# A 14th ring slot in place of two buffers for high parts, and four gathers for five

### What does this kernel compute?

```python
D_MODEL, SEQ, D_FF, N_EXPERTS, TOP_K = 1024, 256, 2816, 8, 2
def swiglu(h, w_gate, w_up, w_down):
    return (jax.nn.silu(h @ w_gate) * (h @ w_up)) @ w_down

def moe_swiglu(h, router_w, w_gate, w_up, w_down):
    logits = (h @ router_w).astype(f32)
    top_val, top_idx = lax.top_k(logits, TOP_K)
    top_w = jax.nn.softmax(top_val, axis=-1)
    gates = jnp.sum(jax.nn.one_hot(top_idx, N_EXPERTS, dtype=f32) * top_w[..., None], axis=-2)
    y = jnp.zeros_like(h)
    for e in range(N_EXPERTS):
        y = y + gates[..., e:e + 1].astype(h.dtype) * swiglu(h, w_gate[e], w_up[e], w_down[e])
    return y
```

### What was edited?

The ring gets a 14th slot while the experts run. It lies over two buffers more of `w_hi`, so that two are left for high parts (`E_HIGHS`). Four gathers take the place of five: each now serves one large and one small position, at positions 0, 3 and 5 after the first. Fewer high parts are made before the route is known (`EARLY`), the add-backs in the last position are made later (`BACK`), five matmuls that nobody reads stand at the start of layer 0, and the matmuls that keep TensorE busy during the choice of experts have another shape.

```diff
--- before.py
+++ after.py
@@ -39,7 +39,7 @@
 PIECE = UNIT // 2
 RING = 12
 HIGHS, LOWS = 6, 3
-E_RING, E_HIGHS = 13, 4
+E_RING, E_HIGHS = 14, 2
 
 
 IN_BLOCKS = [(0, 512), (512, 256), (768, 512), (1280, 512), (1792, 512)]
@@ -110,9 +110,9 @@
 RANKED = [(list(FIXED_AT) + SORTED_AT).index(p) for p in range(POSITIONS)]
 
 
-GATHERS = [((0, 0), (2, 1)), ((1, 0),), ((4, 0), (3, 1)), ((6, 0), (5, 1)), ((7, 0),)]
-GATHER_IN = {0: 1, 2: 2, 4: 3, 6: 4}
-INFO_IN = {0: 0, 1: 1, 3: 2, 5: 3, 7: 4}
+GATHERS = [((0, 0), (2, 1)), ((1, 0), (3, 1)), ((4, 0), (5, 1)), ((7, 0), (6, 1))]
+GATHER_IN = {0: 1, 3: 2, 5: 3}
+INFO_IN = {0: 0, 1: 1, 4: 2, 6: 3}
 HALF_OF = {0: 0, 2: 1, 3: 0, 5: 1, 6: 0}
 N_GATHERS = len(GATHERS)
 GATHER_OF = {p: g for g, who in enumerate(GATHERS) for p, _ in who}
@@ -129,14 +129,14 @@
 TURNED = {17: 0, 18: 1, 33: 2, 34: 3, 45: 4, 46: 5}
 PICK_TURN = 20
 
-EARLY = 3
+EARLY = 1
 
 
 WARM_COPY, WARM_CHOICE, WARM_MARK = 2, 10, 5
 
 
 
-START_BUSY = 7
+START_BUSY, HOLD_BUSY = 7, 5
 
 
 PROB_TURN, RET_TURN, ATT_OUT, RET_OUT, YR_TURN = 13, 14, 15, 17, 20
@@ -166,7 +166,7 @@
 FULL_KEY = COUNT_SCALE * P + 8
 SMALL_KEY = COUNT_SCALE * SLOTS_S + 8
 LAST = N_EXPERTS - 1
-BACK = {10: 0, 18: 1, 26: 2, 34: 3}
+BACK = {18: 0, 25: 1, 33: 2, 40: 3}
 
 
 def constants():
@@ -276,7 +276,7 @@
         raw_base = nc.sbuf_base
         raw = sb("raw", [P, RING, UNIT])
         w_hi = sb("w_hi", [P, HIGHS, PIECE], F32R)
-        raw_last = nc.alloc_sbuf_tensor_at("raw_last", [P, UNIT], F32, offset=raw_base + 4 * RING * UNIT)
+        raw_last = nc.alloc_sbuf_tensor_at("raw_last", [P, E_RING - RING, UNIT], F32, offset=raw_base + 4 * RING * UNIT)
         w_lo = sb("w_lo", [P, LOWS, PIECE], F32R)
         x_sb = sb("x_sb", [P, TT, D_MODEL])
         aT_hi = sb("aT_hi", [P, DK, SEQ], F32R)
@@ -536,7 +536,7 @@
         for u, (kind, _, _) in enumerate(front):
             front_total[u % RING] += landed_by(kind)
             front_landed.append(front_total[u % RING])
-        slot_order = [(FRONT_UNITS + n) % RING for n in range(RING)] + [RING]
+        slot_order = [(FRONT_UNITS + n) % RING for n in range(RING)] + list(range(RING, E_RING))
         e_slot = [[slot_order[(FFN_UNITS * s + m) % E_RING] for m in range(FFN_UNITS)] for s in range(POSITIONS)]
         e_landed, e_total = [[] for _ in range(POSITIONS)], [0] * E_RING
         for s in range(POSITIONS):
@@ -556,7 +556,7 @@
             return raw_slot(slot)[:, half * PIECE:(half + 1) * PIECE]
 
         def raw_slot(slot):
-            return raw[:, slot, :] if slot < RING else raw_last[:]
+            return raw[:, slot, :] if slot < RING else raw_last[:, slot - RING, :]
 
         def expert_high(s, q):
 
@@ -666,7 +666,7 @@
                     s_old, m_old = s - 1, m - E_RING + FFN_UNITS
                 elif r > 0:
                     r, s_old, m_old = r - 1, LAST, FFN_UNITS - 1
-                elif m == RING:
+                elif m >= RING:
                     sp.wait_ge(piece_used, FRONT_PIECES)
                     return
                 else:
@@ -1546,6 +1546,8 @@
                         mark_slots(place_of, r, GATHER_IN[s])
                     if s in GATHER_IN and q in (58, 60):
                         gather_low(r, GATHER_IN[s], (q - 58) // 2)
+                    if s in INFO_IN and q < 2:
+                        gather_low(r, INFO_IN[s], 2 + q)
                     if q in UP_S:
                         c = UP_S[q]
                         dve.wait_ge(small_used, small_pieces(r, s) + (q + 1))
@@ -1653,6 +1655,9 @@
             first = 0
             for layer in range(DEPTH):
                 turn_h(2 * layer)
+                if layer == 0:
+                    for again in range(HOLD_BUSY):
+                        mm(psum[:, 4, 0:P], ident, ident, True, True)
                 for s in range(MIX_PIECES):
                     if s < IN_PIECES:
                         b = IN_UNIT_BLOCK[s // 2]
@@ -1839,6 +1844,18 @@
                 for again in range(count):
                     mm(bank(6 + again % 2), aT_hi[:, 0, 0:P], aT_lo[:, 0:2, :].rearrange("p k t -> p (k t)"), True, True)
 
+            def busy_tiles(count):
+                tokens, moving = aT_hi[:, 0, 0:64].bitcast(F32), aT_lo[:, 0:2, :].rearrange("p k t -> p (k t)").bitcast(F32)
+                for again in range(1):
+                    for h in range(2):
+                        mm(psum[64 * h:64 * h + 64, 6, :], tokens, moving, True, True)
+                for again in range(count // 2):
+                    for j in range(4):
+                        mm(psum[32 * j:32 * j + 32, 7, 0:SEQ], tokens[:, 0:32], moving[:, 0:SEQ], True, True)
+                for again in range(1):
+                    for h in range(2):
+                        mm(psum[64 * h:64 * h + 64, 6, :], tokens, moving, True, True)
+
             pe.wait_ge(rw_landed, 16)
             for k in range(DK):
                 pe.wait_ge((rT_act, rT_vec)[k // 2 % 2], 2 * (k // 4) + k % 2 + 1)
@@ -1850,7 +1867,7 @@
                 ins = pe.matmul(psum[:, 5, 256 + t * N_EXPERTS:256 + (t + 1) * N_EXPERTS], logits_T[:, t * P:(t + 1) * P],
                                 ident[0:N_EXPERTS, 0:N_EXPERTS], is_transpose=True, start=True, stop=True, skip_group_check=True)
             ins.then_inc(logits_done, 1)
-            keep_busy(WARM_CHOICE)
+            busy_tiles(WARM_CHOICE)
 
             pe.wait_ge(c_landed, 16)
             pe.wait_ge(mask_made, 1)
@@ -1959,6 +1976,9 @@
                     weights = raw_piece(slot, q % 2)
                     if q in (0, 2, 4, 6):
                         pe.wait_ge(g_small, copied(r, GATHER_OF[s]) + (q // 2 + 1))
+                    if s in INFO_IN and HAS_BIG[INFO_IN[s]] and q in (0, 8):
+                        pe.wait_ge(g_hi, highs(r, INFO_IN[s]) + (2 if q == 0 else 4))
+                        pe.wait_ge(g_lo, highs(r, INFO_IN[s]) + (2 if q == 0 else 4))
                     if q == 32:
 
                         pe.wait_ge(e_gate, chunks(r, s) + 1)
```

### Where does the old version spend its time?

One profiled execution on the slowest core, in us unless ns is written; L12 is line 12 of the kernel. 1 busy time (PEld: TensorE's weight loads), 2 busy tenths in 40 slices (PEclk: granted clock), 3 DMA queues, 4 the chain that ended last, 5 costly groups with the idle time before them and its releaser, 6 DMA issues.

```text
span 1092.4 us, 15687 instructions
## 1 busy us (share of the span) xinstructions
PE 1063.2 (97%) x5449; PEld 806.2 (74%) x5449; DVE 703.1 (64%) x863; ACT 611.8 (56%) x784; POOL 30.6 (3%) x41
## 2 busy tenths in 40 slices
PE   8999999999999999999999999999999999999994
PEld 6887888888788768884458888886548888888341
DVE  5877555554677699971049988994019998996111
ACT  6745544443563378761048778883018888885002
POOL 1200000000001000000000000000000000000000
PEclk9999999999999999999999999999999999999998
DMA  9974669556454449989999999999999999999993
GB/s 338 365 244 154 193 193 337 179 181 194 150 178 158 165 157 379 355 319 361 414 410 406 413 408 408 408 411 406 406 412 410 403 414 410 385 416 408 399 414 156
DMA packets 115375, 352.72 MB, mean 323 GB/s; under 512 B 7380, under 2 KB 36276, under 8 KB 107040
## 3 DMA queue, kind: packets, MB, share of 16 engines
q1 hardware_dynamic: 112752, 341.16, 82.3%
q0 software_dynamic: 2144, 9.92, 2.5%
q10 hardware_dynamic: 400, 0.63, 0.2%
HBM read 348.36 MB, written 8.78 MB: 327 GB/s over the span
## 4 chain that ended last, share of the span: by engine, by line
PE 84%; DMA 8%; DVE 3%; issue 1%; ACT 1%; SPq 1%; ACTq 0%; DVEq 0%; POOLq 0%
PE psum L1598 81%; DMA raw<-in_exp_w_gate 4%; PE psum L1595 4%; DMA raw<-in_exp_w_down 2%; SPq L710 1%; DVE w_lo L584 1%; DMA scratch<-oe,row_e 1%; DMA bucket_sb<-const_buckets 1%; DMA back<-scratch 1%; DVE prob L1261 1%; DVE w_lo L607 0%; ACT w_hi L600 0%; DVE x_sb L1164 0%; DVE aT_lo L1151 0%; ACT aT_hi L1011 0%
## 5 line engine op out<-in xcount | busy, mean ns | idle before, releaser
L607 DVE TENSOR_TENSOR w_lo<-raw,w_hi 128x1024 fp32r<-128x1024 f32 x306 | 363.1, 1221 | 65.7 <-ACT w_hi L600 42.4
L600 ACT ACTIVATE w_hi<-raw 128x1024 fp32r<-128x1024 f32 x306 | 318.4, 1060 | 91.4 <-PE psum L1598 59.8
L1598 PE MATMUL psum<-w_hi,aT_hi 128*128 128x512 f32 (+1 forms) x900 | 335.9, 378 | 8.1 <-ACT w_hi L600 3.4
L1598 PE MATMUL psum<-w_hi,aT_lo 128*128 128x512 f32 (+1 forms) x900 | 331.0, 373 | 0.0
L1598 PE MATMUL psum<-w_lo,aT_hi 128*128 128x512 f32 (+1 forms) x900 | 241.1, 373 | 0.3 <-DVE w_lo L607 0.2
L1598 PEld LDWEIGHTS psum<-w_hi,aT_hi 128*128 128x128 f32 x900 | 169.9, 189 | 40.3 <-ACT w_hi L600 5.2
L1598 PEld LDWEIGHTS psum<-w_hi,aT_lo 128*128 128x128 f32 x900 | 169.9, 189 | 28.4
L1598 PEld LDWEIGHTS psum<-w_lo,aT_hi 128*128 128x128 f32 x900 | 161.5, 189 | 32.0 <-DVE w_lo L607 1.5
L575 ACT ACTIVATE w_hi<-raw 128x1024 fp32r<-128x1024 f32 x118 | 124.0, 1059 | 88.7 <-PE psum L1598 85.3
L584 DVE TENSOR_TENSOR w_lo<-raw,w_hi 128x1024 fp32r<-128x1024 f32 x118 | 145.2, 1239 | 44.1 <-PE psum L1598 43.1
L1598 PE MATMUL psum<-raw,aS 128*64 128x512 f32 (+3 forms) x578 | 111.4, 535 | 0.0
(11 more groups left out here) (237 smaller groups left out, 799.9 us busy)
## 6 DMA issues: line engine op xcount, KB each, us to landing
raw<-in_exp_w_down SPq DMA_DIRECT2D x80, 1024.0 KB, 17.8
raw<-in_exp_w_up SPq DMA_DIRECT2D x60, 1024.0 KB, 18.6
raw<-in_exp_w_gate SPq DMA_DIRECT2D x59, 1024.0 KB, 18.4
raw<-in_exp_w_up SPq DMA_DIRECT2D x24, 768.0 KB, 9.8
raw<-in_w_in SPq DMA_DIRECT2D x17, 1024.0 KB, 6.5
raw<-in_exp_w_gate SPq DMA_DIRECT2D x21, 768.0 KB, 10.4
raw<-in_ffn_w_gate SPq DMA_DIRECT2D x22, 512.0 KB, 4.0
raw<-in_ffn_w_up SPq DMA_DIRECT2D x22, 512.0 KB, 5.2
```

The lines of the kernel that those rows point to most:

```text
L600: nc.scalar.activation(expert_high(s, q), raw_piece(slot, q % 2), ACT.Copy).then_inc(hi_made, 1)
L607: eng.tensor_tensor(w_lo[:, q % LOWS, :], raw_piece(e_slot[s][q // 2], q % 2), expert_high(s, q).bitcast(F32), ALU.subtract).then_inc(lo_v ...
L1598: return pe.matmul(dst, a, b, start=start, stop=stop, skip_group_check=True)
```

### How fast was the old version?

| | before |
|---|---|
| time, median of 3 runs | 1094.36 us (1092.77 to 1095.69) |
| profiled execution | 1094.27 us, its span 1092.4 us |
| PE busy | 1063.2 us (97%) |
| VectorE busy | 703.1 us (64%) |
| ScalarE busy | 611.8 us (56%) |
| DMA, whole span | 352.72 MB, mean 323 GB/s |
| granted clock, mean | 0.993 |

### Did it help?

Change in run time: +8.0%.

The changed kernel takes 1182.89 us (median of four runs, 1181.45 to 1184.01) against 1094.42 us for the kernel before on the same chip: 88.5 us or 8.0% longer, ratio 1.0796 with a 95% interval of 1.0771 to 1.0821. Its profiled span is 1179.6 us against 1092.4, 87.2 us more, and the mean granted clock is 0.994 against 0.993.

The account below looks back on a forecast made before the run. Large experts were taken as set by TensorE, small ones by DMA; two buffers would put large ones in a copy loop. Some 95 us lost, about 20 and 5 back, written as net +66: 1160 us, range 1120 to 1190.

Parts of the forecast that it names:

- a loop of 3.1 us for two pieces would replace TensorE's 1.36 us per piece: Large experts, two buffers: copy and subtraction loop gives 1.55 us per piece, 12.5 us more per large expert.
- gate, up and turn work would add 6 to 8 us to each large expert: Large experts: with no buffered lead, this ScalarE and VectorE work falls into the loop, 6 to 8 us more.
- five large experts would cost about 95 us: Each large expert goes from 93 to about 112 us, so five cost some 95 us more.
- about 25 us would come back: Savings against the loss: about 20 us from small experts' vanished weight waits, about 5 us from one gather fewer.
- The forecast's sum: Net of the large experts' loss and what comes back: about +66 us, giving 1160 us.
- the small experts' waits for weights: Three small experts: these waits vanish since DMA now runs ahead, estimated 20 us back.
- a gather fewer: Among the experts: one gather is dropped, about 5 us back.
- the later add-backs would move little: Later add-backs, named together with the dummy matmuls: both move little; no size given.
- one slot more might decide, with the loop overlapping: Other side: loop overlaps better, DMA sets the end, slot gives 2.5 us; about 1088 us; faster by over 0.3%: 0.07.

### Why was the prediction right, and where a term was off?

**The main cause.** With the buffers for high parts (the float32r copies of weight pieces) cut from four to two, ScalarE's copy, VectorE's subtraction and TensorE's two products with the low part became one loop that sets the pace: 3.14 us for two pieces, 1.57 each, where TensorE needs 1.36. Together with other work of the same engines that now falls into the loop, this made the five large experts' positions 94.0 us longer; the three small ones gave 8.6 back. With four buffers and 13 slots in the weight ring put back, and all else of the change kept, the kernel took 1095.79 us, 0.9994 times the kernel before (0.9981 to 1.0007); with three buffers and 13 slots 1096.75 us (1.0005); with two and 13 slots 1185.42 us (1.0807); with two and 14 slots, the change itself, 1182.89 us (1.0796).

**That a loop of 3.1 us for two pieces would replace TensorE's 1.36 us per piece: right.** The changed kernel's chain goes round in 3.14 us, 1.57 us a piece, so 66 x 0.21 = 13.9 us per large expert if all 66 pieces go at that pace, where 12.5 were said. That it is the length of the loop, and not the buffers or the slot laid over them, was shown by shortening one link: with only half of each copy made, 0.63 us in place of 1.06, the piece is back at 1.36 us and the kernel at 1125.89 us, with the buffers, slots and gathers of the change. And three buffers spread the same loop over three pieces, 3.14 / 3 = 1.05 us, under 1.36: a large position then takes 93.9 us against 93.0 with four.

**That gate, up and turn work would add 6 to 8 us to each large expert: right in size, though read from the chain and not isolated.** This is the work of ScalarE and VectorE on the hidden parts, between the products of gate and up and those of down. From turn to turn, a large position without a gather grew from 93.0 to 113.5 us, 20.4 in all; 13.9 for the loop leave 6.5. Over the five whole positions the growth is 18.8 us each, which leaves 4.9. With half of each copy left out, and so with the loop back at TensorE's own pace, the five were still 7.8 us each over the kernel before, and the chain then ran through that work at the places where hidden parts are made and turned. No run took this work out by itself.

**That five large experts would cost about 95 us: right.** They grew by 17.4, 14.1, 23.1, 21.9 and 17.5 us, 94.0 together. Some of that closeness is luck: the loop came out 1.4 us per expert above its term, and the rest below its own.

**That about 25 us would come back: this term was mis-sized.** It was 8.6 us, in the three small positions. Of the gap between 1160 and 1182.89 us this makes some 16. The forecast's sum makes another 4, since its own terms give 95 - 25 = 70 us, where it wrote 66; and the start took 1.9 us more. The forecast took 20 us for the small experts' waits for weights and 5 us for a gather fewer, but there was less to win. In the changed kernel the small positions 1 and 4 take 60.7 us each, as TensorE runs them without a wait; before, the three took 62.9, 65.0 and 71.0, which is 16.8 us over that pace, a gather of 4.0 us included. The kernel before shows why the waits looked longer than they were, in its chain at the end of position 1 and in the windows view of the same stretch:

```profile
535.81 22.74 DMA raw<-in_exp_w_gate
...
545.00:600.00 55.00, 52.39 (x230) 36.66 (x227) 36.62 (x33) 34.86 (x38) 1.02 (x1) 0.97 1.03 408
```

The chain holds 22.74 us of one transfer of weights, but TensorE was idle for only 55.00 - 52.39 = 2.6 us, as it still had products to make for most of that time; around the end of position 4, from 735 to 820 us, it was idle for 1.2. And of the 16.8 us, 8.2 stayed in the last position (68.9 us in place of 60.7). The gather by itself was not tried; with four buffers put back, the whole regrouping left the time unchanged.

**That the later add-backs would move little: so with four buffers, not shown in the changed kernel.** With four buffers put back, the later add-backs and the rest of the change left the time as it was (0.9994). In the changed kernel the add-backs (results read back from memory and added) are where the last position kept its 8.2 us: a wait of 5.66 us, and some 2.7 more by a lower clock behind it. Once weights no longer bind there, the chain runs through the scatter of the last large expert and the four reads of results, one after another, between the weights on the DMA queues. The changed kernel's chain in the last position:

```profile
1100.59 6.87 DMA scratch<-oe,row_e
...
1107.75 7.39 DMA back<-scratch
...
1116.69 7.63 DMA back<-scratch
...
1125.98 8.06 DMA back<-scratch
...
1135.70 8.76 DMA back<-scratch
...
1145.63 0.62 DVE hid_e L1556
```

And its timeline, in position 4 and there (in brackets, TensorE's idle time and what ended it):

```profile
850.26 17.39 PE L1600 MATMUL psum<-raw,heS 128*64 128x512 f32 x80
...
1146.29 0.90 PE L1597 MATMUL psum<-cst,hid_e 128*128 128x128 f32 x3 [5.66 <-DVE hid_e L1556]
1147.12 20.05 PE L1600 MATMUL psum<-raw,heS 128*64 128x512 f32 x80
```

The fourth add stands ahead of the last hidden part in VectorE's order, and TensorE is idle for 5.66 us for it. Whether the old order of add-backs would have been better was not tried; the four reads follow each other in either, and by the code the fourth add stood ahead of the last hidden part before, too (at piece 34, now 40, the hidden part being made at 43).

**That one slot more might decide, with the loop overlapping: did not happen.** Removing the 14th slot from the changed kernel gave 1185.42 us (1.0807, 1.0773 to 1.0841) against 1.0796 with it, a difference within the intervals. By the timelines the slot gave 1.6 and 1.7 us at the two small positions in the middle (60.7 us each with it, 62.3 and 62.4 without). In the large positions weights no longer bind while TensorE waits for copies: from 700 to 800 us DMA moved 294 GB/s, where it had moved some 410 before.

```profile
700.00:800.00 100.00, 95.02 (x427) 66.49 (x427) 75.72 (x73) 65.78 (x72) 0.00 (x0) 1.00 0.87 294
```

### What carries over to other kernels?

Count the buffers between two engines by the loop that frees them: the time from the consumer's release round to its next use, divided by the consumer's time per piece, rounded up, here 3.14 / 1.36 = 2.3, so three. In this one loop, tried with four, three and two, a buffer above that number was nearly free to take away (four to three cost 0.9 us in the position compared); below it every piece pays, and all odd work of the engines in the loop comes on top. Before memory is moved from such a buffer to a prefetch ring, look at which of the two the chain runs through; and count what "comes back" from the idle time of the engine, not from the length of a transfer in the chain, and only after asking which wait stands next in line.

### What did the runs show that I had not expected?

The last position lost time to the clock after its wait. Windows view of the changed kernel (busy us and count by engine, clock, DMA share, GB/s):

```profile
1140.00:1147.00 7.00, 1.34 (x6) 0.50 (x3) 1.75 (x2) 0.00 (x0) 0.00 (x0) 0.91 1.02 418
1147.00:1152.00 5.00, 5.00 (x13) 1.49 (x14) 0.00 (x0) 0.49 (x1) 0.00 (x0) 0.50 1.00 409
1152.00:1157.00 5.00, 5.00 (x24) 1.64 (x22) 0.00 (x0) 0.00 (x0) 0.00 (x0) 0.95 0.99 395
```

TensorE was busy for 1.34 of 7 us, and the granted clock then stood at 0.50, which is 1.2 GHz of 2.4, for the next 5 us: 13 matmuls in place of 24. The 80 products behind the wait took 20.05 us, where the same 80 took 17.39 at full clock in position 4, so a wait of 5.66 us cost some 2.7 us more. The Trainium skill (TensorE: Matmul & The Clock Gate, Part 1) says that the gate goes by how busy TensorE has been of late; the trace agrees, with the 0.50 right behind the idle stretch. The kernel before shows a smaller case in its last position, where the first add stood ahead of a hidden part: TensorE was idle for 2.59 us, the granted clock was 0.66 from 1028 to 1033 us, and 12 products took 4.43 us that take 2.80 in the changed kernel, which has no wait at that place. The large positions, with TensorE waiting a little in every piece, kept the full clock (1.00 from 600 to 680 us).

Half the columns did not halve the copy: 1024 columns took 1059 ns and 512 took 631, so about 0.2 us of each copy doesn't depend on the width, if the rest goes with it.
